# Attention outputs and softmax denominators regrouped by PSUM bank, with one post operation for both halves

## The edit

In both stages the first bank of a pair now receives the attention outputs of both heads, and the second bank the denominators of both. Before, each bank held the output of one head and the denominator of the other. With that, one reciprocal (A) or one logarithm (B) over 128 partitions stands in place of two over 64, and one output multiply over 128 partitions in place of two over 64. The matmuls are as many and as large as before; in each step the second one takes the values as weights in place of the ones, and the fourth the ones.

```diff
@@ -790,37 +790,31 @@
             st, sp_ = (kb == 0), (kb == NT - 1)
             P.add("pe", lambda e: e.matmul(bank(OB1, slice(0, 64)), VA[:, kb, kv, :], PT[pi][:, 0, :], start=st, stop=sp_),
                   reads=[("VA", kb), ("PT", pi)], writes=[("ps", OB1)])
-            P.add("pe", lambda e: e.matmul(bank(OB1, slice(64, 128)), ones_bf, PT[pi][:, 1, :], start=st, stop=sp_),
-                  reads=["ones_bf", ("PT", pi)], writes=[("ps", OB1)])
+            P.add("pe", lambda e: e.matmul(bank(OB1, slice(64, 128)), VA[:, kb, kv, :], PT[pi][:, 1, :], start=st, stop=sp_),
+                  reads=[("VA", kb), ("PT", pi)], writes=[("ps", OB1)])
             P.add("pe", lambda e: e.matmul(bank(OB2, slice(0, 64)), ones_bf, PT[pi][:, 0, :], start=st, stop=sp_),
                   reads=["ones_bf", ("PT", pi)], writes=[("ps", OB2)])
-            P.add("pe", lambda e: e.matmul(bank(OB2, slice(64, 128)), VA[:, kb, kv, :], PT[pi][:, 1, :], start=st, stop=sp_),
-                  reads=[("VA", kb), ("PT", pi)], writes=[("ps", OB2)])
+            P.add("pe", lambda e: e.matmul(bank(OB2, slice(64, 128)), ones_bf, PT[pi][:, 1, :], start=st, stop=sp_),
+                  reads=["ones_bf", ("PT", pi)], writes=[("ps", OB2)])
 
         def a_post(i):
             hp, qc, kb = itersA[i]
             g = i // NT
             OB1, OB2 = (4, 5) if (g % 2 == 0 or MERGE) else (6, 7)
             qsl = slice(qc * 512, (qc + 1) * 512)
-            lo, hi = slice(0, 64), slice(64, 128)
             if MERGE:
                 P.add("dve", lambda e: e.tensor_copy(out=OBs[0], in_=bank(OB1)), reads=[("ps", OB1)], writes=["OBs0"])
                 P.add("dve", lambda e: e.tensor_copy(out=OBs[1], in_=bank(OB2)), reads=[("ps", OB2)], writes=["OBs1"])
-                s1 = lambda sl: OBs[0][sl, :]
-                s2 = lambda sl: OBs[1][sl, :]
+                o_src, d_src = OBs[0], OBs[1]
                 r1, r2 = ["OBs0"], ["OBs1"]
             else:
-                s1 = lambda sl: bank(OB1, sl)
-                s2 = lambda sl: bank(OB2, sl)
+                o_src, d_src = bank(OB1), bank(OB2)
                 r1, r2 = [("ps", OB1)], [("ps", OB2)]
-            P.add("dve", lambda e: e.reciprocal(out=Rt[lo, :], in_=s2(lo)), reads=r2, writes=["RtL"])
-            P.add("dve", lambda e: e.reciprocal(out=Rt[hi, :], in_=s1(hi)), reads=r1, writes=["RtU"])
+            P.add("dve", lambda e: e.reciprocal(out=Rt, in_=d_src), reads=r2, writes=["RtL", "RtU"])
             P.add("dve", lambda e: e.tensor_tensor(out=Tt, in0=Rt, in1=GT[:, hp, qsl], op=ALU.mult),
                   reads=["RtL", "RtU"] + [("GT", hp, qc)], writes=["Tt"])
-            P.add("dve", lambda e: e.tensor_tensor(out=GT[lo, hp, qsl], in0=s1(lo), in1=Tt[lo, :], op=ALU.mult),
-                  reads=r1 + ["Tt"], writes=[("OG", hp, qc, 0)])
-            P.add("dve", lambda e: e.tensor_tensor(out=GT[hi, hp, qsl], in0=s2(hi), in1=Tt[hi, :], op=ALU.mult),
-                  reads=r2 + ["Tt"], writes=[("OG", hp, qc, 1)])
+            P.add("dve", lambda e: e.tensor_tensor(out=GT[:, hp, qsl], in0=o_src, in1=Tt, op=ALU.mult),
+                  reads=r1 + ["Tt"], writes=[("OG", hp, qc, 0), ("OG", hp, qc, 1)])
 
         nA = len(itersA) if KNOBS.get("p3", True) else 0
         if nA:
@@ -913,9 +907,9 @@
                     open_groups = (part == 1)
                 esk_u = eskrow[:, 4 * kv:4 * kv + 4, :].rearrange("p (hh u) q -> p u hh q", u=2)
                 if open_groups:
-                    P.add("pe", lambda e, blk=blk: e.matmul(bsl(bank(OB1, slice(64, 128)), blk), ones_bf[0:1, :], esk_u[:, 1, :, :],
+                    P.add("pe", lambda e, blk=blk: e.matmul(bsl(bank(OB2, slice(64, 128)), blk), ones_bf[0:1, :], esk_u[:, 1, :, :],
                                                             start=True, stop=False),
-                          reads=["ones_bf", "eskrow"], writes=[("ps", OB1)])
+                          reads=["ones_bf", "eskrow"], writes=[("ps", OB2)])
                     P.add("pe", lambda e, blk=blk: e.matmul(bsl(bank(OB2, slice(0, 64)), blk), ones_bf[0:1, :], esk_u[:, 0, :, :],
                                                             start=True, stop=False),
                           reads=["ones_bf", "eskrow"], writes=[("ps", OB2)])
@@ -929,32 +923,30 @@
                     P.add("pe", lambda e, blk=blk, kb=kb, ptl=ptl, first=first, last=last: e.matmul(
                         bsl(bank(OB1, slice(0, 64)), blk), VB[:, kb, kv, :], ptl, start=first, stop=last),
                         reads=[("VB", kb)] + rdp, writes=[("ps", OB1)])
-                    P.add("pe", lambda e, blk=blk, ptu=ptu, first=first, last=last: e.matmul(
-                        bsl(bank(OB1, slice(64, 128)), blk), ones_bf, ptu, start=False, stop=last),
-                        reads=["ones_bf"] + rdp, writes=[("ps", OB1)])
+                    P.add("pe", lambda e, blk=blk, kb=kb, ptu=ptu, first=first, last=last: e.matmul(
+                        bsl(bank(OB1, slice(64, 128)), blk), VB[:, kb, kv, :], ptu, start=first, stop=last),
+                        reads=[("VB", kb)] + rdp, writes=[("ps", OB1)])
                     P.add("pe", lambda e, blk=blk, ptl=ptl, first=first, last=last: e.matmul(
                         bsl(bank(OB2, slice(0, 64)), blk), ones_bf, ptl, start=False, stop=last),
                         reads=["ones_bf"] + rdp, writes=[("ps", OB2)])
-                    P.add("pe", lambda e, blk=blk, kb=kb, ptu=ptu, first=first, last=last: e.matmul(
-                        bsl(bank(OB2, slice(64, 128)), blk), VB[:, kb, kv, :], ptu, start=first, stop=last),
-                        reads=[("VB", kb)] + rdp, writes=[("ps", OB2)])
+                    P.add("pe", lambda e, blk=blk, ptu=ptu, first=first, last=last: e.matmul(
+                        bsl(bank(OB2, slice(64, 128)), blk), ones_bf, ptu, start=False, stop=last),
+                        reads=["ones_bf"] + rdp, writes=[("ps", OB2)])
 
         def b_post(g):
             kv, np_ = groupsB[g]
             OB1, OB2 = (4, 5) if g % 2 == 0 else (6, 7)
             tsl2 = slice(np_ * 256, (np_ + 1) * 256)
-            P.add("act", lambda e: e.activation(out=RtB[0:64, :], in_=bank(OB2, slice(0, 64)), func=AF.Ln), reads=[("ps", OB2)], writes=["RtL"])
-            P.add("act", lambda e: e.activation(out=RtB[64:128, :], in_=bank(OB1, slice(64, 128)), func=AF.Ln), reads=[("ps", OB1)], writes=["RtU"])
+            P.add("act", lambda e: e.activation(out=RtB, in_=bank(OB2), func=AF.Ln), reads=[("ps", OB2)], writes=["RtL", "RtU"])
             P.add("act", lambda e: e.activation(out=RtB, in_=RtB, func=AF.Exp, scale=-1.0), reads=["RtL", "RtU"], writes=["RtL", "RtU"])
+
             def gview(parts):
                 return GT[parts, 4 + 2 * kv:6 + 2 * kv, tsl2].rearrange("p h (b q) -> p b h q", b=2)
             gjobs = [("GT", 4 + 2 * kv + j, np_ // 2) for j in range(2)]
             P.add("dve", lambda e: e.tensor_tensor(out=v4(TtB), in0=v4(RtB), in1=gview(slice(0, 128)), op=ALU.mult),
                   reads=["RtL", "RtU"] + gjobs, writes=["Tt"])
-            P.add("dve", lambda e: e.tensor_tensor(out=gview(slice(0, 64)), in0=v4(bank(OB1, slice(0, 64))), in1=v4(TtB[0:64, :]), op=ALU.mult),
-                  reads=[("ps", OB1), "Tt"], writes=[("OGB", kv, np_, 0)])
-            P.add("dve", lambda e: e.tensor_tensor(out=gview(slice(64, 128)), in0=v4(bank(OB2, slice(64, 128))), in1=v4(TtB[64:128, :]), op=ALU.mult),
-                  reads=[("ps", OB2), "Tt"], writes=[("OGB", kv, np_, 1)])
+            P.add("dve", lambda e: e.tensor_tensor(out=gview(slice(0, 128)), in0=v4(bank(OB1)), in1=v4(TtB), op=ALU.mult),
+                  reads=[("ps", OB1), "Tt"], writes=[("OGB", kv, np_, 0), ("OGB", kv, np_, 1)])
 
         OVL = KNOBS.get("overlap5", False)
         ytile = [f32v(o_QKA + i * 1024, 1024) for i in range(3)]
```

## The program it belongs to

```python
# A: global attention, 8 heads of 64, 2 key/value heads
s = jnp.einsum('bqkgd,bskd->bkgqs', qblk, k, preferred_element_type=jnp.float32) * scale
p = jax.nn.softmax(s, axis=-1)
o = jnp.einsum('bkgqs,bskd->bqkgd', p.astype(v.dtype), v)
oa = global_attention(qa, ka, va) * jax.nn.silu(ga)
...
# B: windowed attention, +-128 tokens, relative bias and a sink per head
m = jnp.maximum(jnp.max(s, axis=-1, keepdims=True), sk)
e = jnp.exp(s - m)
p = e / (jnp.sum(e, axis=-1, keepdims=True) + jnp.exp(sk - m))
o = jnp.einsum('bnkgqs,bnskd->bnqkgd', p.astype(v.dtype), vb)
ob = window_attention(qb, kb, vb, rel_table, sink_b[l]) * jax.nn.silu(gb)
y = jnp.concatenate([oa, ob], axis=-1) @ w_out[l]
```

## The kernel as it stood

| | before |
|---|---|
| time, median of 3 runs | 724.14 us (719.41 to 724.3) |
| profiled execution, its own time | 721.64 us |
| span of the slowest core in it | 719.8 us |
| spans of the 8 cores | 712.0 to 719.8 us |
| PE busy | 573.9 us, 80% |
| ACT busy | 474.2 us, 66% |
| DVE busy | 424.4 us, 59% |
| POOL busy | 68.3 us, 9% |

### Its profile

One profiled execution on the slowest core, in us unless ns is written; L12 is line 12 of the kernel. 1 busy time (PEld: TensorE's weight loads), 2 busy tenths in 40 slices (PEclk: granted clock), 3 DMA queues, 4 the chain that ended last, 5 costly groups with the idle time before them and its releaser, 6 DMA issues.

```text
span 719.8 us, 13079 instructions; the slowest of 8 cores (712.0 to 719.8 us)
## 1 busy us (share of the span) xinstructions
PE 573.9 (80%) x3504; PEld 226.7 (31%) x3504; DVE 424.4 (59%) x534; ACT 474.2 (66%) x734; POOL 68.3 (9%) x60
## 2 busy tenths in 40 slices
PE   0223467887999988699999999999975877777995
PEld 0223123333444444122222222222222333332442
DVE  1223725545675556345566546664568999993775
ACT  3540237255314688899999999999974766762443
POOL 3000200000000000000000000000012344340000
PEclk9999989789999999799999999999995555657998
DMA  8999982122321300450000000000000000000886
GB/s 177 242 245 169 158 88 27 26 27 26 38 30 15 30 1 2 70 136 1 1 1 1 2 1 1 2 2 1 1 1 1 2 1 2 1 0 26 295 296 232
DMA packets 33342, 42.88 MB, mean 60 GB/s; under 512 B 16324, under 2 KB 25796, under 8 KB 33270
## 3 DMA queue, kind: packets, MB, share of 16 engines
q0 software_dynamic: 24064, 13.93, 15.7%
q1 hardware_dynamic: 9206, 28.12, 12.2%
HBM read 47.56 MB, written 8.40 MB: 78 GB/s over the span
## 4 chain that ended last, share of the span: by engine, by line
PE 68%; DMA 11%; DVE 11%; ACT 4%; issue 3%; another core or an unknown queue 1%; POOL 0%; DVEq 0%; ACTq 0%; POOLq 0%
PE psum L773 12%; PE psum L605 12%; PE psum L791 12%; PE psum L981 8%; PE psum L795 8%; DMA big<-w_ada 7%; DVE big L899 7%; PE psum L636 6%; DMA big<-w_in 4%; PE psum L929 3%; PE psum L935 2%; PE psum L438 1%; ACT big L614 1%; ACT big L612 1%
## 5 line engine op out<-in xcount | busy, mean ns | idle before, releaser
L781 ACT ACTIVATE big<-psum 128x1024 bf16<-128x1024 f32 x256 | 235.2, 1154 | 1.1 <-PE psum L775 1.0
L816 DVE RECIPROCAL big<-psum 64x512 f32<-64x512 f32 x16 | 53.6, 3350 | 101.1 <-PE psum L797 101.1
L605 PE MATMUL psum<-big 128*128 128x512 bf16 x448 | 101.5, 385 | 5.6 <-DMA big<-w_in 5.6
L791 PE MATMUL psum<-big 128*64 128x512 bf16 x256 | 103.8, 405 | 0.3 <-ACT big L781 0.3
L793 PE MATMUL psum<-big 128*64 128x512 bf16 x256 | 103.8, 406 | 0.0
L775 PE MATMUL psum<-big 64*128 64x512 bf16 x256 | 99.9, 391 | 0.0
L773 PE MATMUL psum<-big 64*128 64x512 bf16 x256 | 96.4, 377 | 2.4 <-ACT big L781 2.4
L797 PE MATMUL psum<-big 128*64 128x512 bf16 x256 | 97.5, 381 | 0.0
L795 PE MATMUL psum<-big 128*64 128x512 bf16 x256 | 97.5, 381 | 0.0
L899 POOL TENSOR_TENSOR big<-big 128x512 bf16<-128x512 f32 x32 | 46.5, 1474 | 301.3 <-ACT big L894 252.1
L894 ACT ACTIVATE big<-psum 128x1024 f32<-128x1024 f32 x48 | 47.4, 1022 | 38.2 <-DVE big L899 31.3
(11 more groups left out here) (114 smaller groups left out, 949.2 us busy)
## 6 DMA issues: line engine op xcount, KB each, us to landing
big<-x SPq DMA_DIRECT2D x32, 512.0 KB, 8.8
out<-big SPq DMA_DIRECT2D x16, 512.0 KB, 3.6
big<-w_ada POOLq DMA_DIRECT2D x6, 1024.0 KB, 34.9
big<-w_in POOLq DMA_DIRECT2D x14, 256.0 KB, 4.6
big<-w_out POOLq DMA_DIRECT2D x1, 2048.0 KB, 20.5
big<-scr SPq DMA_DIRECT2D x8, 192.5 KB, 3.4
big<-w_in POOLq DMA_DIRECT2D x1, 1024.0 KB, 70.4
big<-w_in POOLq DMA_DIRECT2D x1, 768.0 KB, 76.5
```

The costliest lines, as they stand in the source:

```text
L605: P.add("pe", lambda e, kc=kc, wi=wi, nt=nt, fb=fb: e.matmul(bank(fb), wbuf[wi][:, kc, :], hT[:, kc, nt * 512:(nt + 1) * 512], start=(kc = ...
L781: P.add("act", lambda e: e.activation(out=PT[pi], in_=psum[:, sL:sL + 2, :], func=AF.Exp), reads=[("ps", sL), ("ps", sU)], writes=[("PT", ...
L791: P.add("pe", lambda e: e.matmul(bank(OB1, slice(0, 64)), VA[:, kb, kv, :], PT[pi][:, 0, :], start=st, stop=sp_), reads=[("VA", kb), ("PT" ...
```

## A guess before measuring

The prediction took ScalarE and TensorE to bound the global attention and VectorE the windowed stage. It summed 724.1 - 4.1 - 12.8 - 1.3 = 706 us, range 699 to 715.

## Measured

Change in run time: -2.3%.

| | before | after |
|---|---|---|
| time, median of 10 runs each | 724.22 us | 707.02 us |
| ratio, 95% interval | | 0.9765 (0.9737 to 0.9794) |
| span of the slowest core in the profile | 719.8 us | 705.3 us |
| median of the spans of the 8 cores | 716.6 us | 702.3 us |
| DVE busy | 424.4 us | 352.0 us |

What follows compares the result with a forecast made beforehand.

Steps and rivals of the forecast that it cites:

- the seam of the two attention stages: Last group's normalisation in the global stage, exposed before the windowed stage: one reciprocal and one multiply go, 4.1 us.
- the groups of the windowed stage: Windowed stage: multiply 0.72 us and most of 0.38 us idle saved, 0.2 taken back; 0.85 us for 15 groups, 12.8 us.
- the last group's chain: End of the windowed stage, up to the projection: a logarithm and a multiply go, 0.59 + 0.69 = 1.3 us.
- the multiply that the prediction counted in each group: Windowed stage, VectorE: one of two output multiplies goes with its gap, 0.72 us per group.
- in the windowed stage VectorE sets the pace: Windowed stage: VectorE bounds a group of 6.59 us, idle only 0.38 us, waiting for the ScalarE exponential.
- The price for GpSimd: Windowed stage: with less post work VectorE's bias multiplies overlap GpSimd's longer; 0.2 us per group taken back.
- What was expected to stay: Global stage matmuls: operands swap between banks, but count, shapes and pairing of column halves stay; no change expected.
- the strongest slower case: Paired matmuls with the same weights stop overlapping: 512 pairs cost 50 us, kernel about 756 us; chance of slower 0.03.
- The room that TensorE was said to have: Windowed stage: TensorE, waiting there, was said to have room for the shorter period, 5.5 us at best.

## Looking back

### Why the prediction was right in its total and wrong in its mechanism

The forecast was 706 us (699 to 715), and 707.02 us was measured. Its sum was 4.1 us at the seam of the two attention stages, 12.8 us in the groups of the windowed stage and 1.3 us in the last group's chain; the traces of before and after show 3.55 us at the seam and 11.6 us for the two other terms: 1.6 us in the last group's chain, from its last bias multiply to the end of its last output multiply (6.87 and 5.28 us), and so 10.0 us in the groups. These 15.2 us lie inside the interval of the measured ratio (0.9765, 0.9737 to 0.9794: 15 to 19 us); the 2 us more of the two times are found in no stage. That the sum came out near is luck: the multiply that the prediction counted in each group and the leg that really became shorter happen to be of one size, 0.72 us.

**The main cause: one logarithm of 0.6 us per group left a ring that sets the period of the windowed stage.** The ring runs from a group's third exponential over the logarithms and the exponential of the division to the next group's first exponential, from there to GpSimd's first bias multiply, and from that, by the buffer that is used again, to the next third exponential. It lasted 6.60 us a group before and 5.91 after; its part with the logarithms went from 2.86 to 2.14 us. With the whole change kept but two logarithms in place of one, the windowed stage lasted 106.6 us against 97.1 with the change and 108.8 before, and a group 6.54 us: 9.5 of the 11.6 us hang on the logarithm.

**The step that failed: "in the windowed stage VectorE sets the pace".** The prediction took the removed output multiply at its full 0.72 us in each group, and the logarithm only for the 0.38 us of VectorE's idle time that it would end. It is the other way round. With the whole change kept but two output multiplies in place of one, a group still lasted 5.90 us and the stage 99.0 us: the multiply is worth 1.9 us in all, of which 0.8 us falls in the last group's chain. The mistake was to read VectorE's nearly full queue (0.38 us idle of 6.59) as work. Its bias multiplies wait in their rows for GpSimd's, and the four of a group end 4.7 us after GpSimd's start, whether VectorE came to them 0.2, 0.7 or 1.0 us after that: 4.69 us with the change, 4.71 before, 4.69 with the multiply split again. And with two logarithms again and one multiply, VectorE, by then with no more to do than in the changed kernel, stood idle 1.6 us of each group while the period was 6.54 us. Time taken from VectorE ahead of them turned into a longer wait: the four rows grew from 3.97 to 4.47 us.

**The price for GpSimd was a right suspicion with a wrong role.** The prediction took back 0.2 us a group because VectorE and GpSimd would run beside each other for longer. The rows grew by 0.5 us, and that cost nothing by itself, since GpSimd's start, not VectorE's load, sets the next group. With GpSimd's share given to VectorE, six multiplies took 3.78 us where four had taken 4.47, and the windowed stage lasted 92.9 us in place of 97.1. The Trainium skill, SBUF — State Buffer, "Who interferes with whom", says that a VectorE instruction with two SBUF inputs contends with a GpSimd instruction that reads SBUF, and that the one that comes second waits. These traces agree: 3.78 us for six without GpSimd against 3.97 us for four with it.

**The seam was right, a little too large.** 4.1 us was priced, 3.55 came. The gate multiply there went from 0.69 to 1.25 us, since it moved into the time of GpSimd's first bias multiplies; with these given to VectorE it lasted 0.69 us again. With the global stage changed alone, the seam on each core was the same 6.28 us in place of 9.83 and the windowed stage stayed at 108.8 us. The kernel's time in that run, 0.9989 of before (0.9962 to 1.0017), does not show the seam.

**What was expected to stay stayed.** The global stage lasted 237.31 us before and 237.33 after, so swapping the weights between banks cost the matmuls nothing, and the strongest slower case, pairs of matmuls that no longer overlap, did not come: the two matmuls of a pair begin 0.003 us apart in the median, before and after. (The 0.2 us of overlap that this case was priced by stood on no row.) VectorE lost 72 us of busy time, some 54 us of it reciprocals of the global stage; of what went from that stage, only the last group's share, at the seam, shortened the kernel.

**The room that TensorE was said to have is nearly used up.** By the profile, the wait before the third exponentials was ended by VectorE before, and after mostly by TensorE's score matmuls. ScalarE's exponentials of stage B, before and then after (busy, mean | idle before, releasers):

```profile
L894 ACT ACTIVATE big<-psum 128x1024 f32<-128x1024 f32 x42 | 41.5, 1022 | 25.8 <-DVE big L899 22.1 <-PE psum L884 3.4
```

```profile
L888 ACT ACTIVATE big<-psum 128x1024 f32<-128x1024 f32 x42 | 41.4, 1017 | 25.8 <-PE psum L878 16.5 <-DVE big L893 5.4 <-POOL big L893 3.9
```

Still, the ring sets most of the groups. Without the first two groups of each core, the time from GpSimd's start to the third exponential was 2.01 to 2.03 us in all 112 groups before; after, it was 1.99 to 2.04 in 81 of 112, 2.06 to 2.09 in 27 and 2.32 in four. So the way through TensorE is now about as long as the ring and holds back some groups by 0.05 us; with GpSimd out of the ring the period fell to 5.43 us, and what would come of shortening TensorE's part was not tried.

### What to carry to other kernels

A queue that is nearly full is not yet the one that sets the pace: if its rows stretch and shrink with another engine's start, they hold waits, and work taken from it buys little. Look for the ring instead, from an instruction to the same instruction of the next group over buffers and program order on each engine, and add up its legs; a small operation in one of the legs counts once per group at full length. Where two merges come in one change, undo each alone before crediting either.

### What the runs showed of the hardware

VectorE's multiply of two SBUF operands, 0.69 us alone, was held up beside GpSimd's multiplies, as at the seam (1.25 us); its multiply with one operand from PSUM was not: before, the output multiply that began at 575.50 us lasted 0.69 us although GpSimd's ran from 575.49 on. Who came second waited: where VectorE began its bias multiplies 0.1 us ahead, GpSimd's two lasted 3.38 us in place of 2.94. The Trainium skill, SBUF — State Buffer, "Who interferes with whom", says of instructions with at most one SBUF input that they do not contend with GpSimd, outside the modes that use two ports; the rows at 575.49 and 575.50 us agree.

At 512 elements in each partition, twice the partitions cost nothing: reciprocal 3361 ns on 64 and 3358 on 128, output multiply 0.69 us on both, logarithm 0.58 to 0.59 us on both.
